# Moving the two elementwise products of a recurrent unit from GpSimd to VectorE

**Profile.** How to read it: one execution, slowest core, us unless ns; L and a number is a source line. 1 busy time by engine, 2 the same in 40 slices (tenths; PEclk the granted TensorE clock), 3 DMA queues, 4 the chain that set the end, 5 groups by cost and what they waited for, 6 DMA issues and landing times. The chain is left out here.

```text
span 4179.3 us, 45236 instructions
## 1 busy us (share of the span) xinstructions
PE 2797.9 (67%) x15856; PEld 1170.4 (28%) x15856; DVE 2585.8 (62%) x5782; ACT 1215.1 (29%) x3912; POOL 1608.7 (38%) x1324
## 2 busy tenths in 40 slices
PE   3598967666566666657678867676676666666554
PEld 0255533322222222213221214433332222222111
DVE  1227358886766676678745445656887667676444
ACT  0112123332222322323332223522333223222222
POOL 0000024444444444445444441423544444444443
PEclk8799978887887788878899988888887878888777
DMA  9610079999999999999999995208999999999998
GB/s 400 244 41 15 1 313 412 416 412 421 421 418 420 415 416 418 421 418 411 414 421 420 420 420 201 79 25 349 415 418 404 419 420 414 419 419 415 420 419 338
DMA packets 212948, 1473.26 MB, mean 353 GB/s; under 512 B 28176, under 2 KB 30480, under 8 KB 45168
## 3 DMA queue, kind: packets, MB, share of 16 engines
q0 software_dynamic: 184320, 1342.26, 77.7%
q1 hardware_dynamic: 28400, 128.10, 7.8%
HBM read 1468.08 MB, written 2.20 MB: 352 GB/s over the span
## 5 line engine op out<-in xcount | busy, mean ns | idle before, releaser
L889 POOL DMA_INDIRECT peer_UV<-in_peer_uv,peer_experts x1280 | 1525.1, 1192 | 2384.1 <-PE peer_psY L1310 1602.3
L1310 PE MATMUL peer_psY<-peer_UV,peer_diag 64*64 64x512 f32 x10240 | 1651.3, 767 | 1114.6 <-ACT peer_diag L947 1074.2
L1185 DVE CUSTOM_DVE_ANT_0 peer_UV<-peer_UV,peer_h 128x1024 f32<-128x1024 f32 x1280 | 1564.8, 1224 | 1023.2 <-DMA peer_UV<-in_peer_uv,peer_experts 1020.5
L1310 PEld LDWEIGHTS peer_psY<-peer_UV,peer_diag 64*64 64x64 f32 x10240 | 382.2, 157 | 2188.8 <-ACT peer_diag L947 1735.0
L929 ACT ACTIVATE peer_act_out<-peer_dots 128x2 f32<-128x2 f32 x640 | 130.6, 204 | 2081.7 <-DVE peer_dots L1185 2081.7
L947 ACT ACTIVATE peer_diag<-all_fold,peer_wgt 128x64 f32<-128x64 f32 x1280 | 375.8, 340 | 20.9
L937 ACT ACTIVATE peer_wgt<-peer_act_out,peer_gate 128x1 f32<-128x1 f32 x1280 | 307.4, 287 | 21.5 <-ACT peer_act_out L929 0.2
L1240 PEld LDWEIGHTS peer_psq<-peer_hT,early_space 128*128 128x128 f32 x1536 | 193.1, 208 | 69.1 <-issue 57.9
L1240 PE MATMUL peer_psq<-peer_hT,early_space 128*128 128x128 f32 x1536 | 202.2, 294 | 10.4 <-DMA early_space<-in_peer_wq 8.6
L1240 PEld LDWEIGHTS peer_psq<-peer_hT,peer_wq 128*128 128x128 f32 x1024 | 132.1, 212 | 52.2 <-issue 39.6
L1240 PE MATMUL peer_psq<-peer_hT,peer_wq 128*128 128x128 f32 x1024 | 138.2, 299 | 12.0 <-DMA peer_wq<-in_peer_wq 10.8
(11 more groups left out here) (207 smaller groups left out, 2378.4 us busy)
## 6 DMA issues: line engine op xcount, KB each, us to landing
mod_W<-in_mod_wT SPq DMA_DIRECT2D x24, 2048.0 KB, 23.7
peer_UV<-in_peer_uv,peer_experts POOLq DMA_INDIRECT x1280, 11.1
peer_EW<-in_rg_w_inT SPq DMA_DIRECT2D x20, 512.0 KB, 8.0
early_space<-in_rg_w_inT SPq DMA_DIRECT2D x20, 512.0 KB, 3.5
early_space<-in_peer_wq SPq DMA_DIRECT2D x1, 7168.0 KB, 24.2
peer_wq<-in_peer_wq SPq DMA_DIRECT2D x1, 7168.0 KB, 25.1
ab_WA<-in_ab_w_in SPq DMA_DIRECT2D x1, 4096.0 KB, 17.6
ab_WB<-in_ab_w_in SPq DMA_DIRECT2D x1, 4096.0 KB, 27.3
```

The costliest lines, as they stand in the source:

```text
L889: pool.indirect_dma_start(UV[:, g % RING, :], None, uv_tab, bass.IndirectOffsetOnAxis(ap=experts[:, j % 2, s : s + 1], axis=0)).then_inc(u ...
L1185: nc.vector.tensor_tensor_reduce(UV[:, r, 0:D], UV[:, r, 0:D], h[:, j % 2, :], 1.0, 0.0, ALU.mult, ALU.add, dots[:, g % DOTS : g % DOTS + ...
L1310: ins = nc.tensor.matmul(psY[held, i, :], diag[rows, g % DIAGS, :], UV[rows, g % RING, D + PART * c : D + PART * c + PART], start=(hd == 0 ...
```

**Starting point.**

- median of 3 runs: 4175.59 us (4174.41 to 4178.49)
- profiled execution: 4181.05 us, span 4179.3 us
- busy share of the span: PE, DVE, ACT, POOL: 67%, 62%, 29%, 38%
- granted TensorE clock, mean: 0.835
- L1545, first product on GpSimd, 20 times: 39.7 us, in 2584.4 to 2745.8 us
- L1549, second product on GpSimd, 20 times: 43.7 us, in 2618.4 to 2763.6 us
- VectorE idle before L1602, by L1549: 43.8 us, four times

**Task.**

```python
def rglru_coeffs(xr, wa, ba, wx, bx, lam):
    r = jax.nn.sigmoid(jnp.einsum('bnhi,hij->bnhj', xb, wa).reshape(b, n, D_RNN) + ba)
    i = jax.nn.sigmoid(jnp.einsum('bnhi,hij->bnhj', xb, wx).reshape(b, n, D_RNN) + bx)
    log_a = -RG_C * r * jax.nn.softplus(-lam)
    u = jnp.sqrt(-jnp.expm1(2.0 * log_a)) * (i * xr)
    return jnp.exp(log_a), u

# per direction d: context scan, then latent scan that starts from its end state
h[t] = a[t] * h[t-1] + u[t]
y = (gelu(gate) * (h_forward + h_backward)) @ w_out
```

**Patch.** VectorE makes both products, and the block of GpSimd in this layer is gone. The first one (`enter`) is issued four units ahead of the scan; the second stands in `scan` between the factor and the scans. The factor (1 + a) is now applied to `IX` before the product with the square root in `Mm`.

```diff
-            @block.gpsimd
-            def _(pool):
-
-                for g0 in range(0, len(units), NBG):
-                    for i in range(NBG):
-                        b, d = units[g0 + i]
-                        pool.wait_ge(ri_taken, 2 * (g0 + i) + 2)
-                        nc.gpsimd.tensor_tensor(IX[:, i, :], IX[:, i, :], XC[:, b, :], ALU.mult).then_inc(gx_ready, 1)
-                    for i in range(NBG):
-                        pool.wait_ge(gx_ready, g0 + i + 1)
-                        pool.wait_ge(sqrt_ready, g0 + i + 1)
-                        nc.gpsimd.tensor_tensor(IX[:, i, :], IX[:, i, :], Mm[:, i, :], ALU.mult).then_inc(in_ready, 1)
...
+                def enter(u):
+                    b, d = units[u]
+                    dve.wait_ge(ri_taken, 2 * u + 2)
+                    nc.vector.tensor_tensor(IX[:, u % NBG, :], IX[:, u % NBG, :], XC[:, b, :], ALU.mult).then_inc(gx_ready, 1)
+
                 def scan(u):
                     b, d = units[u]
                     i = u % NBG
                     dve.wait_ge(a_ready, u + 1)
-                    dve.wait_ge(in_ready, u + 1)
+                    dve.wait_ge(gx_ready, u + 1)
                     st.then(
                         nc.vector.scalar_tensor_tensor(
-                            out=Mm[:, i, :], in0=A[:, i, :], scalar=1.0, in1=IX[:, i, :], op0=ALU.add, op1=ALU.mult
+                            out=IX[:, i, :], in0=A[:, i, :], scalar=1.0, in1=IX[:, i, :], op0=ALU.add, op1=ALU.mult
                         )
                     )
+                    dve.wait_ge(sqrt_ready, u + 1)
+                    st.then(nc.vector.tensor_tensor(Mm[:, i, :], Mm[:, i, :], IX[:, i, :], ALU.mult))
...
                 for b in range(NBG + 3):
                     convolve(b)
+                for u in range(NBG - 1):
+                    enter(u)
                 for u in range(len(units)):
+                    if u + NBG - 1 < len(units):
+                        enter(u + NBG - 1)
                     scan(u)
```

More of the change, by code:

```diff
@@ L1373, in mixer_rg_stage @@
         )
-        ri_ready, ri_taken, th_ready, a_ready, gx_ready, in_ready, sqrt_ready, scanned = (
-            m.sem(x)
-            for x in ("ri_ready", "ri_taken", "th_ready", "a_ready", "gx_ready", "in_ready", "sqrt_ready", "scanned")
+        ri_ready, ri_taken, th_ready, a_ready, gx_ready, sqrt_ready, scanned = (
+            m.sem(x) for x in ("ri_ready", "ri_taken", "th_ready", "a_ready", "gx_ready", "sqrt_ready", "scanned")
         )
```

**Estimate beforehand.** The prediction took the slots ScalarE and VectorE hand each other in the recurrent layer as the path: 23.2 us added minus 16.2 removed gives 7.0 us, all on the path, so 4183 us, range 4178 to 4188.

**Effect.** Change in run time: +0.15%.

| | before | after |
|---|---|---|
| median | 4177.19 us (15 runs, 4174.12 to 4179.39) | 4183.63 us (15 runs, 4181.39 to 4186.24) |
| ratio, 95% interval | | 1.0015 (1.0008 to 1.0022) |
| span of the profiled execution | 4179.3 us | 4181.8 us |

The changed kernel is slower by 0.15%: 6.4 us of the medians, 3.3 to 9.2 us by the interval. The forecast was 4183 us.

The account below looks back on a forecast made before the run.

Parts of the forecast that it names:

- The contention removed: Recurrent layer: without GpSimd beside it, VectorE's addition-and-product falls from 2.498 to 0.931 us, scans from 2.19 and 2.88 to 0.69 and 1.28.
- The handovers: Recurrent layer, four times VectorE scans only after a block of square roots: slots freed 4.3, 3.4, 4.8 and 3.7 us earlier, 16.2 us.
- The loop: Blocks 2 to 4: input product four ahead waits for sigmoids that wait for the scan just ended; 6.8 us a unit, 23.2 us added.
- The sum: Recurrent layer: 23.2 us added minus 16.2 us removed, 7.0 us slower, all on the path to the output projection.
- change within 0.2%: Whole kernel: no change beyond 0.2%, on its slow side, 4183 us; chance 0.52.
- The way to clearly slower: TensorE, paced by the loop, drops to its lower clock, 8.1 us a unit instead of 6.05: 5 us more, 4188 us; slower 0.42.

**Why the prediction was right, and where it was off.**

**The main cause.** The kernel is 6.4 us slower (ratio 1.0015, 1.0008 to 1.0022) because the input product stands four units ahead of the scan, directly behind the scan that frees its slot. ScalarE can start the two sigmoids of a unit only when the scan five units back has ended; the next thing in VectorE's order is the input product of just that unit. The 20 units run in four blocks of five. In the last block VectorE waits 1.83 us for ScalarE and then ScalarE 4.18 us for VectorE, 6.70 us a unit instead of 4.0 before. Over the blocks 2 to 4 the twelve steps from unit to unit cost 21.61 us, more than the 17.46 us that the shorter handovers give back. With nothing changed but that product three units ahead, VectorE's waits there fell from 24.9 to 1.1 us and the kernel took 4168.95 us against 4183.63, 0.19% faster than the kernel before (ratio 0.9981, 0.9972 to 0.9991). Of the 21.61 us that took back 17.30; the layer as a whole became 15.4 us shorter, as two handovers gave a little less.

**VectorE's load is the smaller part.** The 40 products on VectorE are 38.5 us, yet its busy time on the page went from 2585.8 to 2585.9 us, since nothing runs beside it on GpSimd in this layer any more. The load shows in the second block: behind each of two convolutions there the products lie on the path, and from the convolution's end to ScalarE's next sigmoid it takes 5.01 us instead of 3.14, 3.7 us for the two. It does so with the input product four or three units ahead. With the product of the square root left on GpSimd and the input product alone on VectorE, four ahead, the loop stands at 5.71 us a unit, the handovers are as long as before, and the kernel took 4188.54 us (ratio 1.0030, 1.0019 to 1.0040), longer than with both.

**The contention removed: right.** The prediction took the scans' and the factor's lengths down to those they had away from GpSimd (0.93 to 0.96, 0.69 and 1.28 us, against up to 2.50, 2.19 and 2.88 beside it). Afterwards the maxima are 0.964, 0.692 and 1.285 us. A collision seen alone shows the shape of it, in the kernel with only the input product on GpSimd: a scan of 0.69 us that started 0.02 us after a GpSimd product of 1.55 us took 2.08 us and ended 0.55 us after it. The Trainium skill, SBUF — State Buffer, § SBUF: two separate sides, says that VectorE and GpSimd share a pair of ports under an exclusive lock: between a VectorE instruction with two SBUF inputs and a GpSimd one that reads SBUF, the one that starts first holds the pair to its end and the other is blocked. That collision agrees nearly: a scan held for the whole product would have ended 0.69 us after it.

**The handovers: right in kind, 1.3 us too small.** Four times VectorE must wait for square roots; with the second product behind them on GpSimd it took 10.3 us at the first from the first square root's start to the end of the first unit's scan (2617.4 to 2627.7), with it on VectorE 5.5 us (2616.3 to 2621.8). The prediction counted 4.3 + 3.4 + 4.8 + 3.7 = 16.2 us of gain, measured are 4.80 + 3.63 + 5.22 + 3.81 = 17.46. At the first one most of the 0.5 us too little comes from the five input products ahead of it, which follow each other every 0.87 us and were counted at 0.96 or more. That the gain belongs to the second product is shown: with only that one back on GpSimd the four stretches were 12.12, 21.34, 22.85 and 40.08 us, as before the change (11.67, 21.35, 22.95 and 40.09).

**The loop: right in kind, 1.6 us too large.** Predicted 6.8 us a unit (1.8 + 0.96 + 4.0), measured 6.70: from the input product's start to the factor's it is 0.88 us. That is 1.2 us over twelve steps; the rest lies in the two steps with a convolution. The steps in the three blocks were to cost 7.9 + 4.1 + 11.2 = 23.2 us and cost 7.08 + 3.73 + 10.80 = 21.61.

**The sum.** Predicted +7.0 us, in the traces it was +4.15 us for the layer, by the timing 6.4 us with an interval of 3.3 to 9.2. Both small errors made the predicted sum too large, by 2.85 us together. Predicted was 4183 us with change within 0.2% as the likeliest case, measured 4183.63 us. That the time came this close is partly luck, as the layer in one pair of traces explains 4.15 of the 6.4 us. The rest is not located, and the interval is wide enough to hold it.

**The way to clearly slower did not come.** It was that TensorE, paced by the loop, would fall to its lower clock and then set the pace, for 5 us more. In the third block, where a projection follows each unit's gates, TensorE started slow, as it had before the change (the first gates took 2.94 us in both kernels). From the second unit on gates and projection took 6.05 us a unit, less than the loop's 6.70, which held in each of the four steps. Between the first sigmoids of that block and the next the granted clock was 0.81 against 0.80 before.

**What GpSimd was good for.** With the input product on GpSimd and only the product of the square root on VectorE the kernel took 4165.18 us (ratio 0.9974, 0.9964 to 0.9984). The handovers' gain is there, the loop is not, and the collisions cost VectorE 15.6 us in place of 19.3 for doing the product itself. Against the input product on VectorE three units ahead (4168.95 us) the gain is small: the layer's stretch is 152.5 us against 153.6, and the rest of the 3.8 us between the medians is not located. The Trainium skill, GPSIMD Engine Reference, § 4.1 Engine selection, sends elementwise products to VectorE, GpSimd being about twice as slow with two inputs. The lengths agree roughly (0.96 us against 1.55 at the least and 1.85 at the median, 1.6 and 1.9 times). That this makes VectorE the better place did not hold here for the input product, whose result is needed only many microseconds later.

**What to carry to other kernels.**

When an engine makes something ahead of time, count how far ahead the input exists at all. In a ring of n slots, the unit n - 1 ahead takes the slot that the step just ended has freed. Working on it at the top of a step means waiting for the other engine each time; with n = 5, going from four ahead to three broke the loop here. Move work off the engine that stretches its neighbour where its result is waited for, as behind the square roots. Where it has slack it can stay: the fastest kernel here left the input product on GpSimd.

**What the runs showed of the hardware that was not expected.**

A GpSimd product costs VectorE time only when the two meet. From the first square roots on, the 15 input products left there cost VectorE 12.5 us when GpSimd made them, and 20 products behind square roots 20.6 us (groups of the kernel that left those on GpSimd: 25.2 + 15.6 + 15.6 + 9.9 + 9.9 + 9.8 = 86.0 us against 19.1 + 12.8 + 12.8 + 6.9 + 6.9 + 6.9 = 65.4 in the changed kernel), and both together 100.1 - 65.4 = 34.7 us in the kernel before. The two parts, 33.1 us, nearly add up.
